# Prompt attention of a two-layer decoder step: the value pass of a query unit moves one unit later

## The edit

The value pass of a unit is issued one step later: step u now holds `values(u - 1)` in the place where `values(u)` was, so it stands behind the transposes of unit u. ScalarE's `output_rows` moves with it (step u does u - 1), and `out_transpose` and `output_columns` of a unit move one step later too (step u does u - 2). Waits and buffers stay. Step 0 has no value pass; behind the loop stand `out_transpose(NU - 2)`, `values(NU - 1)` and `out_transpose(NU - 1)`.

```diff
             def followers(u):
 
-                if u >= 1:
-                    out_transpose(u - 1)
+                if u >= 2:
+                    out_transpose(u - 2)
                 if u + 2 < NU:
                     scores(u + 2)
...
                 for f in PLAN[u][1]:
                     side(f)
-                values(u)
+                if u >= 1:
+                    values(u - 1)
                 for f in PLAN[u][2]:
                     side(f)
+            out_transpose(NU - 2)
+            values(NU - 1)
             out_transpose(NU - 1)
...
                 for f in PLAN[u][1]:
                     side_act(f)
-                output_rows(u)
+                if u >= 1:
+                    output_rows(u - 1)
                 for f in PLAN[u][2]:
                     side_act(f)
+            output_rows(NU - 1)
...
-                if u >= 1:
-                    output_columns(u - 1)
+                if u >= 2:
+                    output_columns(u - 2)
                 if u + 2 < NU:
                     maxima(u + 2)
                 for part in PLAN[u][1:]:
                     for f in part:
                         side_dve(f)
+            output_columns(NU - 2)
             output_columns(NU - 1)
```

## What the kernel has to compute

```
s = (q_lat . c_kv + q_pe . k_pe) * SOFTMAX_SCALE       # queries x keys
s = where(k_pos <= q_pos, s, NEG_INF)                  # causal
p = softmax(s)
o = p . c_kv                                           # the value product
```

## The kernel as it stood

| | |
|---|---|
| median of 3 runs | 2470.17 us (2470.03 to 2471.51) |
| profiled execution, its own time | 2470.76 us |
| its span | 2468.8 us |
| PE busy | 2392.4 us (97%) |
| PEld, DVE, ACT, POOL busy | 2130.4, 1088.7, 555.0, 725.9 us |
| the loop over units | from about 1071 us to about 1493 us of the span |

### Profiler output for the unedited kernel

How to read it: one execution, slowest core, us unless ns; L and a number is a source line. 1 busy time by engine, 2 the same in 40 slices (tenths; PEclk the granted TensorE clock), 3 DMA queues, 4 the chain that set the end, 5 groups by cost and what they waited for, 6 DMA issues and landing times.

```text
span 2468.8 us, 35918 instructions
## 1 busy us (share of the span) xinstructions
PE 2392.4 (97%) x13299; PEld 2130.4 (86%) x13299; DVE 1088.7 (44%) x2033; ACT 555.0 (22%) x990; POOL 725.9 (29%) x474
## 2 busy tenths in 40 slices
PE   8999999999999989899999998989999999999996
PEld 7999999999999978478888886669999999999995
DVE  5344344344244362435545555442433443443446
ACT  3311111111111153233222334632111111111112
POOL 3422232222222270011111113643322322233235
PEclk9999999999999989899999999999999999999998
DMA  5211110110110110100000013312111101101111
GB/s 194 65 39 39 51 48 29 51 51 25 51 51 25 52 41 19 39 18 13 23 18 18 10 52 109 115 57 64 33 44 51 49 27 51 51 25 51 51 34 72
DMA packets 133376, 117.67 MB, mean 48 GB/s; under 512 B 9568, under 2 KB 120632, under 8 KB 133280
## 3 DMA queue, kind: packets, MB, share of 16 engines
q1 hardware_dynamic: 133296, 116.61, 15.3%
HBM read 110.72 MB, written 6.42 MB: 47 GB/s over the span
## 4 chain that ended last, share of the span: by engine, by line
PE 90%; DVE 3%; ACT 2%; issue 1%; DVEq 0%; POOL 0%; ACTq 0%
PE ps L747 23%; PE ps L748 23%; PE ps L749 23%; PE ps L1111 3%; PE ps L1015 2%; PE ps L1098 2%; PE ps L985 1%; PE ps L1029 1%; PE ps L1161 1%; PE ps L1020 1%; PE ps L1061 1%; PE ps L1056 1%; PE ps L1064 1%; PE ps L1065 1%; PE ps L1062 1%
## 5 line engine op out<-in xcount | busy, mean ns | idle before, releaser
L747 PE MATMUL ps<-XH,WGH 128*128 128x368 f32 (+1 forms) x2112 | 695.3, 329 | 4.9 <-DVE XL L1634 3.2
L748 PE MATMUL ps<-XL,WGH 128*128 128x368 f32 (+1 forms) x2112 | 695.8, 329 | 0.0
L749 PE MATMUL ps<-XH,WGL 128*128 128x368 f32 (+1 forms) x2112 | 693.7, 328 | 0.0
L1742 DVE TENSOR_TENSOR XR<-XR,ps 128x512 f32<-128x512 f32 x756 | 510.6, 685 | 8.8 <-PE ps L749 4.2
L1725 DVE TENSOR_TENSOR HF<-SG,ps 128x368 f32<-128x368 f32 x132 | 70.7, 535 | 907.9 <-PE ps L749 895.4
L747 PEld LDWEIGHTS ps<-XH,WGH 128*128 128x128 f32 x2112 | 397.3, 188 | 9.2 <-DVE XL L1634 3.8
L748 PEld LDWEIGHTS ps<-XL,WGH 128*128 128x128 f32 x2112 | 396.9, 188 | 1.8
L749 PEld LDWEIGHTS ps<-XH,WGL 128*128 128x128 f32 x2112 | 397.2, 188 | 0.0
L749 PE MATMUL ps<-WDH,HL 128*128 128x512 f32 (+1 forms) x792 | 313.6, 396 | 0.0
L748 PE MATMUL ps<-WDL,HH 128*128 128x512 f32 (+1 forms) x792 | 311.9, 394 | 0.0
L747 PE MATMUL ps<-WDH,HH 128*128 128x512 f32 (+1 forms) x792 | 310.8, 392 | 0.0
(11 more groups left out here) (234 smaller groups left out, 2970.3 us busy)
## 6 DMA issues: line engine op xcount, KB each, us to landing
RAWG<-ffn_w_gate SPq DMA_DIRECT2D x44, 512.0 KB, 5.8
RAWG<-ffn_w_up SPq DMA_DIRECT2D x44, 512.0 KB, 6.8
RAWD<-ffn_w_down SPq DMA_DIRECT2D x44, 512.0 KB, 3.4
CR<-cache_mla_l SPq DMA_DIRECT2D x64, 160.0 KB, 2.6
XR<-x_prompt SPq DMA_DIRECT2D x8, 512.0 KB, 10.5
WOR<-mla_w_o SPq DMA_DIRECT2D x8, 512.0 KB, 3.4
o_y_prompt<-XR SPq DMA_DIRECT2D x8, 512.0 KB, 2.6
WOA<-mla_w_o SPq DMA_DIRECT2D x7, 512.0 KB, 4.3
```

Source lines behind the costliest of these rows:

```text
L747: pe.matmul(out, w[0], x[0], start=start, stop=False)
L748: pe.matmul(out, w[0], x[1], start=False, stop=False)
L749: return pe.matmul(out, w[1], x[0], start=False, stop=stop)
L1742: dve.tensor_tensor(XR[0:r, t, ds], XR[0:r, t, ds], ps[0:r, 4 + 2 * w + half, :], ALU.add).then_inc(s_row[2 * l + 1], 1)
```

## On the chip

Change in run time: +0.19%.

| | before | after |
|---|---|---|
| median | 2471.12 us (13 runs, 2468.74 to 2473.20) | 2475.24 us (13 runs, 2473.94 to 2477.69) |
| profiled execution, span | 2468.8 us | 2472.1 us |

The ratio is 1.0019, 95% interval 1.0011 to 1.0026: 4.7 us slower (2.7 to 6.4). The forecast was 2475.2, and the interval lies on both sides of the 0.2% line, as its chances had it.

A forecast was written before the change was run, and what follows sets the result against it. The prediction took TensorE's own stream, busy 97% of the span, as the bound. Terms 0 + 3.0 + 0.4 + 1.6 = 5.0 us gave 2475.8 us on the profiled execution, 2475.2 us against the median; range 2470.8 to 2478.0.

The forecast's parts named there:

- the 0.2% line: Difference (4.9 us) that a measurement tells from no change; the forecast lay on it, chances slower 0.46, same 0.48.
- The removed waits at 0: Value passes no longer behind their own unit's evictions: gain 0, as step 62's wait for `OTL` stays; at most 2.5 us.
- Position 7, 3.0 us: Heads 1 to 6: shorter pass uncovers job b's wait for the exponentials, 0.5 us lost each, 3.0 us in all.
- The sign named for it: Job b (L747) would show waits for the exponentials (L1465) six times, about 0.5 us each.
- the lost cover costs nothing: Rival: position 7's exponentials start early enough, only head 0 and tail cost: +2.0 us, 2472.2 us; chance 0.14.
- Head 0, +0.4: Changed pass lengths at three positions of head 0 cost 0.4 us in sum; bounds -0.5 and +0.9.
- All three places: Head 0: position 1 gains 0.9 us, position 2 loses 0.9, position 7 loses about 0.4.
- Behind the loop, 1.6: Tail: a second `output_rows` wait, 0.6 us, and the last pass's wait for `output_columns`, 1.0; bounds 1.2 and 2.0.
- such a loss in the last head: Small unpriced losses, as the last head has no projections to spread its jobs; 0.36 of the forecast's 0.62 to slower.
- waits pay in part: Rival: 2.5 us of PE's idle time and some stalls there go, about +1 us, 2471.2 us; chance 0.08.
- faster: Rival: value passes' 8.3 us of weight-load waits go, less the tail's 1.6: -6.7 us, 2463.5 us; chance 0.06.
- Slower by more: Rival: clock falls at the tail (4.8 us on top) or other side jobs lose cover: 2480.0 us; chance 0.10.

The follow-up runs named there:

- e6: Changed kernel with output_columns ahead of the odd evictions on VectorE; ratio to the kernel before 1.0009 (1.0000 to 1.0018).
- e7: Kernel before, without the lag, with output_columns ahead of the odd evictions on VectorE; ratio 1.0005 (0.9996 to 1.0014).
- e5: Changed kernel with position 6's side jobs as a7, then b7 behind the scores, and position 5's two short projections swapping banks; ratio to the kernel before 1.0001.
- e4: Kernel before, without the lag, with position 6's value pass cut to its first 3 of 6 chunks in all 8 heads; ratio 0.9987.
- e1: Changed kernel with position 6's job b (bank 7) moved from ahead of the transposes to between scores and value pass; ratio to the kernel before 1.0020.
- e8: Changed kernel with the edits of e5 and e6, side jobs filling the drain, and position 3's first key projection ahead of the transposes; ratio to the kernel before 1.0016.
- e9: Changed kernel with the edits of e5 and e6 together; ratio to the kernel before 0.9983 (0.9974 to 0.9992).

## Afterwards

### Why the prediction was right

- **The removed waits at 0**: right for the change as it is. Step 62's wait is 1.29 us in both kernels. The reason given, `OTL` in the way, is shown by e6 and e7. What the prediction did not see is that the lag leaves 0.33 us a head to win behind `OTL`, and 3.5 us in all.
- **Position 7, 3.0 us**: measured 3.60 for the six heads. The wait is 0.51 us, for the 0.5 that was taken; 0.59 us a head is lost in all, since job b's matmuls run slower behind a gap (from job b to the next pass 0.78 us, in e5 without the gap 0.70). e4 makes the loss without the lag and e5 takes it back with the lag, so the mechanism is shown from both sides. The sign named for it, a wait for L1465 by name, did not come: the view says "issue". The rival that the lost cover costs nothing has fallen.
- **Head 0, +0.4**: measured +0.17. All three places are there: from transposes to transposes, less the moved chunks, position 1 won 1.12 us (0.9 priced), position 2 lost 0.93 (0.9) and position 7 lost 0.36 (0.4). Some 0.1 of the 1.12 is the `out_transpose` that left step 1 for the drain, which the prediction did not move.
- **Behind the loop, 1.6**: measured 1.79. The three waits that were named stand in a row (0.46, 0.80, 0.46), of which the kernel before had one of 0.46; the `out_transpose` from step 1 is in the 1.79 too.
- **Head 7**, 0.27 us, all of it at position 0, was not priced; the text had named such a loss in the last head and let it weigh in the chances alone.
- **The sum**: 5.0 forecast, 5.83 in the trace's stretch, 4.7 (2.7 to 6.4) in the times. That the median of 2475.24 us meets the forecast to 0.1 us is luck: the stretch lost 0.8 us more than priced, mostly at position 7, the times show 1.1 us less than the stretch, and the kernel before had a median 0.95 us higher in 13 runs than in the 3 from which the forecast starts.
- **The rivals**: *waits pay in part* and *faster* fell with the wait of step 62. *Slower by more*: the clock did not fall at the changed kernel's tail in its profiled execution, but it fell at e1's, which cost 1.56 us and not the 4.8 that I had priced.

### What to carry to other kernels

Before a step is moved, ask what its length hides for others: here a pass that lost 0.67 us of length gave 0.59 us of it back as a wait six times, and reordering a few side jobs healed it. Here the lag paid only once every producer of the lagged step came early; move the second-last one too, or the wait only changes its name. And a job moved to the front of a step is at the front on every engine that has a part in it: what it pushes back there can land beside another engine's work and take far longer, as e8's sum did, 2.43 us for 0.15.

### What was not expected of the hardware

Runs of one and the same kernel differ with TensorE's granted clock. Of the 33 runs of before beside e1 to e4, the 12 with a mean clock of 0.990 have a median of 2469.37 us and the 10 with 0.987 one of 2472.36: 1.0 us for 0.001. Straight lines through the runs of before on the three chips give 0.8, 1.1 and 1.2. That is less than half of 0.001 of the execution, 2.5 us, and it is a correlation; how it comes about is not shown.

At 1 us for 0.001, stretch and clock together come within 1.0 us of the measured difference for eight of the ten kernels in the table (e1 has 6.0 for 4.9, with the 1.56 us of its drain in both columns, and e9 -2.9 for -4.2); the stretch alone is off by up to 2.5 us. So a part of a 0.1% difference goes with TensorE's granted clock elsewhere: over 11 runs each its mean went from .9875 to .9894, worth some 2 us, in kernels that differ by a few instructions between 1070 and 1510 us. In the profiled executions the clock differs where TensorE works in pieces, at 880 to 920 us (0.79 before, 0.83 after) and 1600 to 1640 us (0.74 in e7 to 0.91 in e5). The runs give each clock to 0.001, so the means are rough. For a gain of this size the trace's own stretch says more than the total.
